# Two transformer blocks on one core: products of split float32 halves replaced by products of whole float32 tiles

## The chip, the core and the metric

The kernel runs on 1 core of one Trainium2 chip. The metric is device time in microseconds: the median of 3 runs of the kernel before is 4008.18 us (4006.51 to 4009.13). The core has a matrix engine (PE, TensorE; its weight loads are listed apart as PEld), a vector engine (DVE), a scalar engine (ACT), GpSimd (POOL), and SyncE (SP), which issues most of the transfers.

## The reference, cut to what matters

Input `x` is 256 tokens of 2048 features, with a context of another 256 tokens. Everything is float32. Two blocks of two layers each follow one another:

```python
# first block: layer 0 sliding-window attention, layer 1 latent attention
for i in range(2):
    shift, scale, gate = split(silu(c) @ ada_w[i] + ada_b[i], 3)      # also for the context
    h, hc = rmsnorm(x) * (1 + scale) + shift, rmsnorm(ctx) * (1 + scale_c) + shift_c
    o, oc = swa_mixer(h, hc, ...) if i == 0 else mla_mixer(h, hc, ...)
    x, ctx = x + gate * o, ctx + gate_c * oc                          # ctx only for i == 0
# second block: layer 0 pooling, layer 1 dilated attention, an MLP after each
for i in range(2):
    h = pool_mixer(x, ...) if i == 0 else dilated_attention(x, ...)
    x = layer_norm(ALPHA * x + h)
    x = layer_norm(ALPHA * x + relu(x @ w_up[i]) ** 2 @ w_down[i])    # 2048 -> 8192 -> 2048
```

Nearly all the arithmetic is products of the tokens with weights that are used once: 608 MB of weights, cut by the host into 580 tiles of 128 partitions x 2048 (four chunks of 128 input features by 512 output features).

## The kernel before, in words

**One product.** Weight tiles arrive through four buffers `raw`, issued by SP. ACT copies each tile to `whi` (`upper`, the copy at L953, to the type float32r) and DVE subtracts to get `wlo` (`rest`, L1347). The activations are kept split in the same way as `x_hi` and `x_lo` (`h`, `hw`, `og`, `yT`, `pT`, `oT` in other stages). For each chunk of 128 features, 128 tokens and 512 output columns, `tile_mm` (L481 to L483) issues three matmuls of 512 columns: high times high, low times high, high times low. The 128 tokens are the stationary operand (the one that PEld loads); the weights stream past it. The result therefore has tokens on the partitions.

**Turning.** A result that the next product contracts must have features on the partitions. It is copied from PSUM, turned by PE 128 by 128 against `ident` (`turn`, L533), copied out as the high half by ACT (`split`) and reduced to the low half by DVE (`lower`, L1376). In the MLP every panel of the hidden layer goes through this (`HS`, `hw_hi`, `hw_lo`).

**The modulation rows** (`ada`, 96 of the 580 tiles) have only four stationary columns of use: the condition of `x` and of the context. Of these tiles 56 run as plain float32 from `raw` (L517, one matmul per chunk, stationary `condL`), 40 as `whi` and `wlo` (L520, L521).

**Order.** Every engine's program is written out by hand in the order of the stages, mostly in loops with counters; there is no planner. Attention of one group of heads is put between the weight products of the next (`swa_step`, `mla_step`). The dilated attention (`dil_step`, L889 scores, L906 values) stands alone after each half of the qkv panels. A layer norm (`layer_norm`, `gain_bias`) normalises on ACT, applies gain and bias on DVE and POOL (L404, L406), and only then PE turns the result.

**PSUM.** Panels accumulate in banks 0 to 3, or 0 and 1 for 256 tokens; banks 4 and 5 are for turning.

Of the kernel before, what the change touches and what calls it, by code (L numbers as in the profile page):

```python
# [15 lines left out]
F32 = mybir.dt.float32  # L17
F32R = mybir.dt.float32r
I32 = mybir.dt.int32
ACT = mybir.ActivationFunctionType  # L20
ALU = mybir.AluOpType
AX = mybir.AxisListType.X

# [18 lines left out]
QBW = 384  # L42


def stages():

    table = [(("ada0_0", 4, 4, 0), ("ada0_1", 4, 4, 0), ("ada0_2", 4, 4, 0)),
             ("swa_kv", 2, 4, 4), ("swa_qg", 8, 4, 4),  # L50
             [("swa_out", 4, 4, 4), ("ada1_0", 4, 4, 0), ("ada1_1", 4, 4, 0), ("ada1_2", 4, 4, 0)],
             ("mla_cq", 1, 4, 2), ("mla_ckv", 1, 4, 4), ("mla_gate", 4, 4, 2),
             ("mla_pair", 8, 2, 6), ("mla_out", 4, 4, 2), ("pool_in", 4, 4, 2), ("pool_group", 4, 1, 2),
# [3 lines left out]
    out, tile, acc, used, direct = {}, 0, 0, 0, 0  # L57
    for run in table:
        mixed = isinstance(run, list)
        run = run if isinstance(run[0], tuple) else (run,)  # L60

        uses = {name: 0 if name == "mla_pair" else tpp - 1 for name, _, tpp, _ in run}
        tstep, ustep = sum(tpp for _, _, tpp, _ in run), sum(uses.values())
        at, used_at = tile, used
        for name, n, tpp, na in run:
            out[name] = Stage(name, n, tpp, na, at, acc, used_at, tstep, ustep, len(run) if mixed else 1, direct, tile // 4)
            at += 1 if mixed else tpp
            used_at += 1 if mixed else uses[name]
            acc += n * na
        tile += run[0][1] * tstep  # L70
        used += run[0][1] * ustep
        if run[0][0] in ("ada0_0", "swa_out"):
            direct += run[0][1] * tstep // 2
    return out, tile


class Stage:

    def __init__(self, name, n, tpp, na, tile, acc, used, tstep, ustep, kstep, before, first):
        self.kstep, self.before, self.first = kstep, before, first
        self.name, self.n, self.tpp, self.na = name, n, tpp, na
        self.tile, self.acc, self.used, self.tstep, self.ustep = tile, acc, used, tstep, ustep
        self.ada = name.startswith("ada")
        if self.ada:

            self.layer, self.sub = int(name[3]), int(name[5])

    def direct(self, k):  # L90


        return self.ada and (self.tile % 4 + k * self.kstep) % 4 >= 2

    def split(self, I, j):

        if self.ada or self.name == "swa_out":
            return 2 * I + 2 * self.first + j + 1 - self.before
        return 4 * I + j + 1 - self.before

    def row(self, b):
        return 12 * self.layer + self.sub + b * 3


def need(eng, sem, value):

    if isinstance(value, int) and value <= 0:
        return
    eng.wait_ge(sem, value)


def each(eng, lo, hi, body):

    with eng.Fori(0, hi - lo) as i:
        body(i + lo)


def col(i, n, w=PW):

    if isinstance(i, int):  # L120
        return slice(i * w, i * w + n)
    return bass.ds(i * w, n)


class Chain:


    def __init__(self, eng, sem):
        self.eng, self.sem, self.n, self.off = eng, sem, 0, 0

    def __call__(self, ins):

        self.tick(ins)
        self.wait()
# [5 lines left out]
    def wait(self):  # L140
        self.eng.wait_ge(self.sem, self.n + self.off)


def counted_loop(eng, chains, lo, hi, body, per):

    starts = [c.n for c in chains]
    with eng.Fori(0, hi - lo) as i:
        for c, n in zip(chains, per):
            c.off = i * n
        body(i + lo)  # L150
    for c, n, start in zip(chains, per, starts):
        assert c.n - start == n, [(c.n - s) for c, s in zip(chains, starts)]
        c.off, c.n = 0, start + n * (hi - lo)


def turns():


    table = [("mod0", 8), ("kT", 2), ("q0", 2), ("swa", 30), ("swa_tail", 8), ("og0", 8), ("gate0", 4),
             ("mod1", 8), ("cq", 1), ("ckv", 1), ("kpe", 1), ("mla", 32),  # L160
             ("og1", 4), ("gate1", 2), ("pool", 4), ("band", 4), ("py", 4), ("ln0", 4), ("up00", 8),
             ("up01", 8), ("ln1", 4), ("qk0", 6), ("att0", 8), ("qk1", 6), ("att1", 8), ("ao", 2),
             ("ln2", 4), ("up10", 8), ("up11", 8)]
    out, n = {}, 0
    for name, k in table:
        out[name] = n
        n += k
    return out


def halves():
# [5 lines left out]
    for name, k in table:  # L177
        out[name] = n
        n += k
# [1823 lines left out]
```

## Time and profile before

| | |
|---|---|
| median of 3 runs | 4008.18 us (4006.51 to 4009.13) |
| span of the profiled execution | 4011.2 us |
| PE busy | 3740.4 us, 93% |
| DVE busy | 1924.9 us, 48% |
| ACT busy | 1458.6 us, 36% |
| mean granted TensorE clock | 0.963 |
| moved by DMA | 633.51 MB, mean 158 GB/s |

The span runs from the first to the last instruction. It is 3.0 us above the median, so no other time of any weight lies around it. Matmuls are pipelined: the busy time of one overlaps the next, so what one costs is read from the distance between starts. PE reaches the end of the last matmul at 3987.9 us; the last layer norm and the output follow.

### The profile page before, as it was taken

How to read it: one execution, taken by the hardware profiler on the slowest of the kernel's cores; microseconds unless marked ns; L12 is line 12 of the kernel's file. 1: busy time of each engine (PE TensorE's matmuls, PEld its weight loads, DVE VectorE, ACT ScalarE, POOL GpSimd, SP SyncE). 2: the span in 40 equal slices, each digit the busy share in tenths (PEclk: the TensorE clock that was granted, in tenths of full speed). 3: DMA queues.
4: the chain of work that ended last, by engine and by line, in shares of the span. 5: the costliest groups of instructions: out<-in, count | busy, mean ns of one | idle time of the engine just before them, and what ended most of it. 6: DMA issues, size and time to landing. Idle time of an engine off the chain costs nothing.

```text
span 4011.2 us, 44663 instructions
## 1 busy us (share of the span) xinstructions
PE 3740.4 (93%) x16548; PEld 2956.3 (74%) x16548; DVE 1924.9 (48%) x2746; ACT 1458.6 (36%) x1557; POOL 51.2 (1%) x36
## 2 busy tenths in 40 slices
PE   7899999899989887999899999998989889999997
PEld 4588777666667654677788888887878778888886
DVE  4354544532255565344555445445444455444544
ACT  3222333422223433333344334334434434333433
POOL 0000000000000000000100000001000010000001
PEclk9899999999989988999999999999999999999998
DMA  8722212235534411344455555554535335555553
GB/s 345 276 76 93 74 53 74 74 147 212 218 147 147 145 57 48 116 162 168 153 183 208 189 189 187 189 189 175 187 117 184 133 134 180 209 191 187 187 189 126
DMA packets 88051, 633.51 MB, mean 158 GB/s; under 512 B 10113, under 2 KB 10886, under 8 KB 12678
## 3 DMA queue, kind: packets, MB, share of 16 engines
q1 hardware_dynamic: 84898, 614.54, 42.1%
q10 hardware_dynamic: 3046, 17.55, 1.1%
q8 instruction: 65, 1.06, 0.1%
q14 instruction: 42, 0.34, 0.0%
HBM read 629.96 MB, written 2.10 MB: 158 GB/s over the span
## 4 chain that ended last, share of the span: by engine, by line
PE 84%; DVE 6%; issue 3%; ACT 3%; DMA 2%; POOL 1%; ACTq 0%; DVEq 0%; SPq 0%; POOLq 0%
PE PS L481 23%; PE PS L483 23%; PE PS L482 23%; PE PS L533 3%; PE PS L517 3%; DMA raw<-in_weights 2%; DVE wlo L1347 2%; ACT whi L953 1%; PE PS L639 1%; PE PS L740 1%; PE PS L741 1%; PE PS L624 1%; PE PS L546 1%; PE PS L753 1%; PE PS L718 1%
## 5 line engine op out<-in xcount | busy, mean ns | idle before, releaser
L1347 DVE TENSOR_TENSOR wlo<-raw,whi 128x2048 fp32r<-128x2048 f32 (+2 forms) x524 | 1184.5, 2261 | 1693.3 <-ACT whi L953 1691.4
L953 ACT ACTIVATE whi<-raw 128x2048 fp32r<-128x2048 f32 (+2 forms) x524 | 989.9, 1890 | 1717.0 <-PE PS L483 1630.2
L481 PE MATMUL PS<-whi,x_hi 128*128 128x512 f32 x1728 | 679.7, 393 | 3.2 <-DVE X L1811 1.8
L483 PE MATMUL PS<-wlo,x_hi 128*128 128x512 f32 x1728 | 674.6, 390 | 0.0
L482 PE MATMUL PS<-whi,x_lo 128*128 128x512 f32 x1728 | 674.1, 390 | 0.0
L481 PE MATMUL PS<-whi,h_hi 128*128 128x512 f32 (+1 forms) x1120 | 451.0, 403 | 30.3 <-DVE wlo L1347 15.6
L483 PE MATMUL PS<-wlo,h_hi 128*128 128x512 f32 (+1 forms) x1120 | 434.9, 388 | 0.0
L482 PE MATMUL PS<-whi,h_lo 128*128 128x512 f32 (+1 forms) x1120 | 434.4, 388 | 0.0
L481 PE MATMUL PS<-whi,hw_hi 128*128 128x512 f32 x1024 | 399.2, 390 | 2.7 <-ACT HS L1259 2.7
L483 PE MATMUL PS<-wlo,hw_hi 128*128 128x512 f32 x1024 | 398.4, 389 | 0.0
L482 PE MATMUL PS<-whi,hw_lo 128*128 128x512 f32 x1024 | 398.4, 389 | 0.0
L481 PEld LDWEIGHTS PS<-whi,x_hi 128*128 128x128 f32 x1728 | 325.9, 189 | 70.3 <-DVE X L1811 2.6
L483 PEld LDWEIGHTS PS<-wlo,x_hi 128*128 128x128 f32 x1728 | 325.3, 188 | 68.4
L482 PEld LDWEIGHTS PS<-whi,x_lo 128*128 128x128 f32 x1728 | 325.8, 189 | 66.2
L481 PEld LDWEIGHTS PS<-whi,h_hi 128*128 128x128 f32 x1120 | 212.7, 190 | 80.2 <-issue 18.3
L482 PEld LDWEIGHTS PS<-whi,h_lo 128*128 128x128 f32 x1120 | 212.8, 190 | 43.1 <-issue 4.3
L483 PEld LDWEIGHTS PS<-wlo,h_hi 128*128 128x128 f32 x1120 | 212.2, 189 | 43.5
L481 PEld LDWEIGHTS PS<-whi,hw_hi 128*128 128x128 f32 x1024 | 192.2, 188 | 44.1 <-ACT HS L1259 4.4
L483 PEld LDWEIGHTS PS<-wlo,hw_hi 128*128 128x128 f32 x1024 | 192.2, 188 | 40.1
L482 PEld LDWEIGHTS PS<-whi,hw_lo 128*128 128x128 f32 x1024 | 192.2, 188 | 39.7
L517 PE MATMUL PS<-raw,condL 128*128 128x512 f32 x448 | 196.8, 592 | 0.0
L517 PEld LDWEIGHTS PS<-raw,condL 128*128 128x128 f32 x448 | 84.9, 190 | 96.1 <-issue 93.8
(246 smaller groups left out, 3343.0 us busy)
## 6 DMA issues: line engine op xcount, KB each, us to landing
raw<-in_weights SPq DMA_DIRECT2D x580, 1024.0 KB, 4.8
lnB<-in_ln ACTq DMA_DIRECT2D x4, 2048.0 KB, 9.2
X<-in_x SPq DMA_DIRECT2D x1, 4096.0 KB, 23.1
X<-in_x ACTq DMA_DIRECT2D x1, 4096.0 KB, 12.3
out_x<-X SPq DMA_DIRECT2D x4, 512.0 KB, 3.1
bands<-in_bands ACTq DMA_DIRECT2D x1, 1024.0 KB, 4.7
scaleB<-in_pool_scale ACTq DMA_DIRECT2D x1, 1024.0 KB, 6.8
ndm<-in_ndm ACTq DMA_DIRECT2D x1, 576.0 KB, 8.6
```

The costliest lines, as they stand in the source:

```text
L481: mm(bank, xh, wh, start=(kc == 0), stop=False)
L482: mm(bank, xl, wh, start=False, stop=False)
L483: last = mm(bank, xh, wl, start=False, stop=(kc == K - 1))
L517: last = mm(o, condL[:, kc, :].bitcast(F32), raw[:, j, c * PW:(c + 1) * PW], start=(kc == 0), stop=(kc == KC - 1))
L533: last = tr(PS[0:rows, 4 + j, n * P:(n + 1) * P], blk, ident[:])
L546: last = mm(PS[:, 7, 2 * c:2 * c + 2], adarow[:, c * P:(c + 1) * P], selcol[:], start=True, stop=True)
L624: mm(PS[:, 6, 0:keys.shape[-1]], qT[:, h, tt * P:(tt + 1) * P], keys, start=True, stop=True).then_inc(swa["s_full"], 1)
L639: last = mm(PS[:, 7, 0:HD], PTb[:, c, :], V0[:, kt, col(g, HD, HD)], start=(c == 0), stop=(c == len(tiles) - 1))
L718: mm(o, xh, wh, start=(c == 0), stop=False)
L740: mm(PS[:, 6, :], qTp[:, h, tt * P:(tt + 1) * P], kTp[:, h, :], start=True, stop=False)
L953: return f(dst, src, ACT.Copy)
L1347: v.tensor_tensor(wlo[:, j % 2, 0:w], raw[:, j, 0:w], whi[:, j % 2, 0:w], ALU.subtract).then_inc(lo_done, 1)
```

## The change

The file is rewritten. What it does, by parts:

1. **No split.** `whi`, `wlo`, all `_hi`/`_lo` tiles, `upper`, `rest`, `split` and `lower` are gone. A product is one float32 matmul per chunk, directly on the landed tile `raw` and an unsplit activation tile. The ring of weight buffers grows from 4 to 10.
2. **Two orientations.** `rows_panel` (L380) keeps 128 tokens stationary and streams 512 weight columns, as before. `cols_panel` (L403, and L638 for three panels of the latent attention's gate) makes 128 x 128 weights stationary and streams 256 tokens (512 in the first layer), so the result has features on the partitions and needs no turning. It serves the gates, the grouped pooling product, the q and k of the dilated attention and the up products of the MLPs. Attention outputs come out turned too: the values are stationary and the turned probabilities stream (L531, L681, L827).
3. **Modulation rows** all run in plain float32 with 4 stationary columns (`ada_row`, L430). Gates' rows and layer 1's rows are moved between later panels. Bias and gains are turned into columns once and applied while PSUM is emptied.
4. **Layer norm.** PE turns the normalised rows before gain and bias (`normed`); ACT and DVE apply these as columns. POOL brings gain and bias into `X` later, beside the products.
5. **Interleaving and unrolling.** Nothing is in loops. The first half's dilated attention stands between the panels of the second half's qkv. The norms of pair p+1 and the products of pair p+2 stand beside the latent attention of pair p, with 3 of its 4 gate panels. Probabilities are divided by their sum on DVE before they are turned.

The core of the diff:

```diff
-                    for c in range(nch):
-                        kc = kc0 + c
-                        wh = whi[:, j % 2, c * w:(c + 1) * w]
-                        wl = wlo[:, j % 2, c * w:(c + 1) * w]
-                        xh, xl = (x[:, kc, tt * P:(tt + 1) * P] for x in lhs)
-                        mm(bank, xh, wh, start=(kc == 0), stop=False)
-                        mm(bank, xl, wh, start=False, stop=False)
-                        last = mm(bank, xh, wl, start=False, stop=(kc == K - 1))
+            def rows_panel(key, tiles, x, banks, w=PW, nch=4, slot=None):
...
+                        for c in range(nch):
+                            kc = nch * k + c
+                            last = mm(PS[:, bank, 0:w], x(kc, t), raw[:, s, c * w:(c + 1) * w],
+                                      start=(kc == 0), stop=(kc == nch * len(tiles) - 1))
+            def cols_panel(key, tiles, x, banks, parts=1, slot=None):
...
+                        o = PS[:, bank, ch % 2 * TOK:(ch % 2 + 1) * TOK] if two else PS[:, bank, :]
+                        for c in range(4):
+                            kc = 4 * k + c
+                            last = mm(o, raw[:, s, c * PW + ch * P:c * PW + (ch + 1) * P], x(kc),
+                                      start=(kc == 0 and first), stop=(kc == 4 * len(tiles) - 1), skip_group_check=True)
-                act.wait_ge(raw_landed[j], 16 * (I + 1))
...
-                copy(whi[:, j % 2, 0:w], raw[:, j, 0:w]).then_inc(hi_done, 1)
-                v.tensor_tensor(wlo[:, j % 2, 0:w], raw[:, j, 0:w], whi[:, j % 2, 0:w],
-                                ALU.subtract).then_inc(lo_done, 1)
-                v.tensor_tensor(lo, src, hi, ALU.subtract).then_inc(tr_free[j], 1)
+            for n, T in enumerate(ring.order):
+                if n >= NR:
+                    done, value = ring.done[n - NR]
+                    sp.wait_ge(done, value)
+                w = tile_width(T)
+                sp.dma_start(raw[:, n % NR, 0:w], a["weights"][T][:, 0:w]).then_inc(landed[n % NR], 16)
+                key = ("row", layer, n)
+                b = open_bank(key, bank)
+                for k, T in enumerate(ada_tiles(layer, n)):
+                    i, s = weight(T)
+                    for c in range(4):
+                        kc = 4 * k + c
+                        last = mm(PS[0:4, b, :], condL[:, kc, :], raw[:, s, c * PW:(c + 1) * PW],
+                                  start=(kc == 0), stop=(kc == KC - 1))
+            for p in range(-2, 8):
+                for s in range(4):
+                    if p >= 0:
+                        mla_step(4 * p + s)
+                    if p + 2 < 8:
+                        for m in PAIR_AT[s]:
+                            pair_mm(p + 2, m)
+                    gate_blocks(p, s)
+                if 0 <= p + 1 < 8:
+                    pair_turn(p + 1)
+            def mlp(layer):
+                for i in range(16):
+                    cols_panel(("up", layer, i), up_tiles(layer, i), xT_all, (2 * (i % 2), 2 * (i % 2) + 1))
+                pe.wait_ge(hid_ready, 32 * (layer + 1))
+                for p in range(4):
+                    rows_panel(("down", layer, p), down_tiles(layer, p), lambda kc, t: hid[:, kc, t * P:(t + 1) * P],
+                               (4 + 2 * (p % 2), 5 + 2 * (p % 2)))
```

How it moves instructions at three places. First PE from the first layer norm of the second block on, where the MLP begins. Before, this stands in the middle of one body of the loop over up panels (`x_hi`, `x_lo` are the activations, `whi`, `wlo` the halves of a weight tile, `HS` a panel of the hidden layer):

```order
L483 MATMUL PS<-wlo,x_hi 128x512
L533 MATMUL PS<-ident,HS 128x128 x8
L481 MATMUL PS<-whi,x_hi 128x512
L482 MATMUL PS<-whi,x_lo 128x512
L483 MATMUL PS<-wlo,x_hi 128x512
```

In the changed kernel the same stretch, from the last panel of the pooling stage through the MLP to the next norm, is four rows (`xT` is the turned activation, `hid` the hidden layer, the numbers behind x are counts):

```order
L380 MATMUL PS<-raw,yT 128x512 x128
L419 MATMUL PS<-ident,X_88 128x128 x32
L403 MATMUL PS<-xT,raw 128x256 x1024
L380 MATMUL PS<-raw,hid 128x512 x512
L419 MATMUL PS<-ident,X_88 128x128 x32
```

Three matmuls of 512 columns per chunk and 128 tokens become one of 512 (down) or, for all 256 tokens and 128 of the outputs, one of 256 (up); the turnings of the hidden layer inside the panels are gone.

Second DVE in the same place. Before, from the squares of the last up panel into the first down panel:

```order
L1792 TENSOR_TENSOR HS<-HS 128x512 x2
L1347 TENSOR_TENSOR wlo<-raw,whi 128x2048 x2
L1798 TENSOR_TENSOR hw_lo<-PS,hw_hi 128x512 x2
L1347 TENSOR_TENSOR wlo<-raw,whi 128x2048 x5
L1811 SCALAR_TENSOR_TENSOR X<-X,PS 128x512 x2
```

Now the whole first MLP on DVE, between the norm's scaling of `X` and the next sums into `X`:

```order
L1581 TENSOR_SCALAR X_88<-X_88,hrs,nmr 128x512 x4
L1586 TENSOR_SCALAR xT<-PS,lncol 128x256 x8
L1595 TENSOR_TENSOR hid<-hid 128x512 x32
L1558 SCALAR_TENSOR_TENSOR X_88<-X_88,PS 128x512 x2
L1561 BN_STATS bn<-X_88 128x6 x2
```

The subtractions are gone; what is left per panel is two squares.

Third PE at the dilated attention of the first half (`qA`, `kA` queries and keys, `SA` probabilities, `VA` values). Now its steps stand between panels of the second half:

```order
L380 MATMUL PS<-raw,xT 128x512 x16
L811 MATMUL PS<-kA_140,qA_138 128x128 x3
L419 MATMUL PS<-ident,SA 128x128 x3
L827 MATMUL PS<-PTa,VA_142 128x128 x6
L380 MATMUL PS<-raw,xT 128x512 x16
L811 MATMUL PS<-kA_140,qA_138 128x256 x3
L419 MATMUL PS<-ident,SA 128x128 x6
L827 MATMUL PS<-PTa,VA_142 128x128 x3
L403 MATMUL PS<-xT,raw 128x256 x32
```

The second half's steps still stand behind one another with no weight product between them.

## Rows read from the trace of the kernel before

**Rows 1.** The page: span, and busy time of the engines.
```profile
span 4011.2 us, 44663 instructions
PE 3740.4 (93%) x16548; PEld 2956.3 (74%) x16548; DVE 1924.9 (48%) x2746; ACT 1458.6 (36%) x1557; POOL 51.2 (1%) x36
```

**Rows 2.** The page: the chain that ended last, by engine.
```profile
PE 84%; DVE 6%; issue 3%; ACT 3%; DMA 2%; POOL 1%; ACTq 0%; DVEq 0%; SPq 0%; POOLq 0%
```

**Rows 3.** Stretches: us, busy by engine (count), granted clock, DMA share, GB/s.
```profile
12.00:175.00 163.00, 137.00 (x388) 74.69 (x388) 63.00 (x44) 59.48 (x44) 0.00 (x0) 0.97 0.89 341
...
1366.00:1595.00 229.00, 184.68 (x772) 117.59 (x772) 141.35 (x478) 83.17 (x175) 0.00 (x0) 0.86 0.16 57
1971.00:2707.00 736.00, 720.25 (x3236) 596.17 (x3234) 363.96 (x248) 288.37 (x209) 12.72 (x8) 0.99 0.52 186
2707.00:3208.00 501.00, 461.27 (x2184) 384.91 (x2184) 222.18 (x221) 207.01 (x216) 12.74 (x8) 0.97 0.44 159
3988.00:4011.00 23.00, 0.00 (x0) 0.00 (x0) 15.64 (x26) 5.75 (x8) 12.84 (x8) 0.54 0.24 92
```

**Rows 4.** Line L483, first and last of its seven matmul groups: duration min/median/max.
```profile
L483 PE MATMUL PS<-wlo,x_hi x1728: 387/389/628, 1746.1 to 3811.5; 128*128 128x512 f32 x192
...
L483 PE MATMUL PS<-wlo,pT_hi x32: 387/389/398, 1849.8 to 1872.7; 128*128 128x512 f32 x32
```

**Rows 5.** Timeline of PE in an up panel: start us, duration us.
```profile
1999.98 0.39 PE L481 MATMUL PS<-whi,x_hi 128*128 128x512 f32 x1
...
2001.34 0.39 PE L481 MATMUL PS<-whi,x_hi 128*128 128x512 f32 x1
```

**Rows 6.** Plain float32 products: timeline of eight, then line L517's records.
```profile
152.33 7.03 PE L517 MATMUL PS<-raw,condL 128*128 128x512 f32 x16
...
L517 PEld LDWEIGHTS PS<-raw,condL x448: 187/190/193, 18.0 to 1139.8; 128*128 128x128 f32 x150
L517 PE MATMUL PS<-raw,condL x448: 590/592/595, 18.2 to 1140.3; 128*128 128x512 f32 x150
```

**Rows 7.** Line L740, the scores of the latent attention: its matmul records.
```profile
L740 PE MATMUL PS<-kTp,qTp x64: 590/631/1223, 1371.3 to 1620.3; 128*128 128x512 f32 x64
```

**Rows 8.** Timeline of PE in the dilated attention's first half.
```profile
2952.37 0.49 PE L533 MATMUL PS<-ident,SA 128*128 128x128 f32 x3
2952.70 1.50 PE L906 MATMUL PS<-VA,PTa 128*128 128x128 f32 x12
2954.04 0.83 PE L889 MATMUL PS<-kA,qA 128*128 128x128 f32 x6
...
2957.66 1.46 PE L889 MATMUL PS<-kA,qA 128*128 128x256 f32 x6
2958.96 0.49 PE L533 MATMUL PS<-ident,SA 128*128 128x128 f32 x3
```

**Rows 9.** Who PE waited for: us in total, times, longest us.
```profile
PE PS L533 <- POOL X L406: 40.2, 6, 12.5
PE PS L520 <- DVE wlo L1347: 35.8, 19, 12.4
PE PS L740 <- DVE mx L1678: 28.9, 9, 10.4
PE PS L481 <- DVE wlo L1347: 15.6, 7, 9.6
PE PS L533 <- ACT PTa L953: 12.6, 8, 2.1
```

**Rows 10.** Timeline of PE at the first layer norm: the first eight turnings.
```profile
1984.27 1.94 PE L533 MATMUL PS<-ident,X 128*128 128x128 f32 x8 [12.47 <-POOL X L406]
```

**Rows 11.** The page: the two splitting lines, busy us and mean ns; weight transfers.
```profile
L1347 DVE TENSOR_TENSOR wlo<-raw,whi 128x2048 fp32r<-128x2048 f32 (+2 forms) x524 | 1184.5, 2261 | 1693.3 <-ACT whi L953 1691.4
L953 ACT ACTIVATE whi<-raw 128x2048 fp32r<-128x2048 f32 (+2 forms) x524 | 989.9, 1890 | 1717.0 <-PE PS L483 1630.2
...
raw<-in_weights SPq DMA_DIRECT2D x580, 1024.0 KB, 4.8
```

More of the change, by code:

```diff
@@ L77 @@
[L77 to L102, printed above, removed]
@@ L105, in need, with ada_tiles @@
[L105 to L122, printed above, removed]
+KEYS = (P, 2 * P)
+NR = 10
+def ada_tiles(layer, n):
+    if layer == 0:
+        return [4 * n + k for k in range(4)]
+    return [88 + 16 * (n // 3) + 4 * k + 1 + n % 3 for k in range(4)]
@@ new lines, in up_tiles, with down_tiles, tile_width, __init__ @@
+def up_tiles(layer, n):
+    return panel_tiles(MLP[layer] + 64 * (n // 8), n % 8, 4)
+def down_tiles(layer, n):
+    return panel_tiles(MLP[layer] + 32, n, 8) + panel_tiles(MLP[layer] + 96, n, 8)
+def tile_width(T):
+    if CKV_TILES[0] <= T <= CKV_TILES[-1]:
+        return 4 * MLA_KVW
+    if MLA_PAIR <= T < MLA_OUT:
+        return (4 * QBW, 2 * PW)[T % 2]
+    return TW
+class Banks:
+    def __init__(self):
+        self.filled, self.given = [0] * 8, [0] * 8
+        self.at = {}
+    def take(self, key, bank, parts=1):
+        before = self.given[bank]
+        self.filled[bank] += 1
+        self.given[bank] += parts
+        assert key not in self.at, key
+        self.at[key] = (bank, self.filled[bank], self.given[bank])
+        return bank, before
@@ L1008, in _ @@
+            load(normg[:], a["normg"], consts_in)
+            load(sink[:], a["sink"], consts_in)
+            for t in range(2):
+                load(X6[:, 4 * t:4 * t + 2, :], a["x"][:, 2 * t:2 * t + 2, :], x_in)
             load(masks[:], a["masks"], swa_in_)
@@ new lines, in _ @@
+            b, v, _ = at[("gate", 0, 1, 3)]
+            act.wait_ge(bank_full[b], v)
+            load(gaterow[4:5, :], a["ada_b"][1][:, 2 * D:3 * D], bias_in)
+            for p in range(4):
+                for n in GATE1_AT.get(p, ()):
+                    gate_kept(1, n - 8)
+                for t in range(4):
+                    act.wait_ge(x_added, 4 * p + t + 1)
+                    need(act, ss_ready, 4 + 4 * p + t)
+                    f(scr1[:], X[t][:, p * PW:(p + 1) * PW], ACT.Square, accum_out=ssq1[:, t, p:p + 1]).then_inc(ss_ready, 1)
@@ new lines, in _ @@
+            act.wait_ge(rows_scaled, 1)
+            for t in range(2, 4):
+                f(X[t], X[t], ACT.Copy, scale=hrs[:, t:t + 1]).then_inc(xn_ready, 1)
+            for c in range(KC):
+                b, n, _ = at[("xt", 1, c // 2, 1)]
+                act.wait_ge(bank_full[b], n)
+                f(hc[:, c, :], PS[:, b, c % 2 * TOK:(c % 2 + 1) * TOK], ACT.Identity, bias=modB[1][:, 1, c:c + 1],
+                  scale=modA[1][:, 1, c:c + 1]).then_inc(bank_free[b], 1)
+            for t in range(2):
+                take(("cq", t), cqS[:, t, :], whole)
@@ new lines, in _, with px_kept @@
+            load(bands[:], a["bands"], bands_in)
+            for n in range(32, 35):
+                mla_step(n)
+            for p in range(4):
+                take(("gate", 1, 0, p), gateB1[:, p * PW:(p + 1) * PW], whole)
+            def px_kept(c):
+                for u in range(2):
+                    take(("px", c, u), xT[:, 4 * c + 2 * u:4 * c + 2 * u + 2, :], lambda b: PS[:, b, :].rearrange("p (c t) -> p c t", c=2))
+            for c in range(4):
+                px_kept(c)
+            b, _, v = at[("mo", 31)]
```

2449 lines of the change are left out of this document (1146 added, 1303 removed), and 3 rows, old and new, of the table table.

## The prediction

> **What bounds the kernel now.** I read the page first: PE is busy for 93% of a span of 4011.2 us, DVE for 48%, ACT for 36% [rows 1], and the chain that ended last runs over PE for 84% [rows 2]. So PE's work sets the time, and work that is taken off DVE and ACT is worth what PE waits for it, not its length. The stretches confirm it: in the first MLP, 736 us long, PE is busy for 720 at a clock of 0.99, and the transfers use half the DMA engines' time; only the first stretch is near the transfers' limit, at 341 GB/s [rows 3]. The second question is what one product costs on PE. A record's length does not tell, since records overlap; the distance between starts does. So I looked at the timeline for runs of each kind of matmul.
>
> **The price of a product.** Split: from 1999.98 to 2001.34 six matmuls start, 0.2267 us each [rows 5], and a product (128 features, 128 tokens, 512 outputs) needs three: 0.680 us. Whole float32: the kernel has it already, in the modulation rows. 56 tiles of four chunks are 224 products, and the trace has 448 records: two matmul passes per product, each with its own weight load [rows 6]. The eight products take 7.03 us in 16 passes; without the last one's length of 0.59 that is 6.44/15 = 0.429 us per pass, 0.859 per product. That this is not a peculiarity of `condL`: the latent attention's scores (8 pairs, 4 score blocks each, 32 matmuls on ordinary float32 tiles) also have 64 records [rows 7]. So unsplit products cost PE 26% more than split ones. For 256 streamed columns, six passes start from 2957.66 to 2958.96, 0.2167 us each, 0.433 per matmul; for 128 columns twelve from 2952.70 to 2954.04, 0.112; three turnings take 0.33, 0.110 each [rows 8]. These agree with 0.429 by the columns, so turning the product round (weights stationary, 256 tokens streamed) neither saves nor costs: 0.433 for 256 tokens by 128 outputs is 0.866 for the work of one 0.859.
>
> **Weights, before.** L483 runs in seven groups, of which the first has 1728 matmuls and the last 32 [rows 4]; together 4224, 64 of them of 320 columns, so 4160 full products: 4160 x 0.680 = 2829 us. The narrow latent panels and the pairs (64 products each of 320, 384 and 512 columns, by their columns) 103. Modulation: 224 x 0.859 and, for 40 split tiles, 320 x 0.2267: 265. Together 3197.
>
> **Weights, after.** Counted from the loops: 2592 products of 512 columns x 0.859 = 2227; 3136 of 256 columns x 0.433 = 1358; the narrow ones 64 x 0.859 x (0.625 + 0.75 + 1) = 131; modulation 384 x 0.859 = 330. Together 4046, **849 more**.
>
> **Turnings.** By the loops 1372 before and 879 after, since the MLPs' hidden layer, the gated outputs, q and k come out turned: 493 x 0.110 = **54 less**. Scores, values, gate rows and pooling bands keep their number of passes, some 220 us by the prices above.
>
> **What PE loses beside its passes.** Before: 4011 - 3197 - 151 - 220 = 443 us: waits, half-clock stretches, the start and the end. What changes of it:
> - The split of weights (1184.5 us on DVE, 989.9 on ACT [rows 11]) goes. Nearly all of it lay beside products; PE waited 35.8 us for it in the modulation rows and 15.6 elsewhere [rows 9]. In their place come the waits of `ada_row` for one bank: eight rows and eight turned columns in the first layer, about 1 us of copying and handing over each: 16. Net -35.
> - Layer norms: PE stands idle for 12.47 us before the first turning, mostly until POOL has applied the bias [rows 10]; three such are in the waits [rows 9]. Gain and bias now come after the turning, and no split of a tile (2.26 us each [rows 11]) stands in DVE's way between statistics and sum, so turning begins about 6 us earlier; but the first product now waits for all 32 turnings (4 x 1.94 at the half clock that the idle time leaves [rows 10]) and their emptying. Late next is that emptying. I keep 2 us each of three: -6.
> - The first half's dilated attention finds cover beside panels, the second stays bare: half of the waits there, in which PTa alone has 12.6 [rows 9]: -15.
> - The latent attention: 229 us with PE busy 184.7 at a clock of 0.86 [rows 3], 28.9 of it waits for the row maximum [rows 9]. Three gate panels (3 x 64 x 0.433 = 83 us) now stand beside the first pairs; the last two pairs have nothing beside them, and DVE's norms and division are late next there. I take -35, between 0 and -60.
> - Other small waits on splitting a turned tile: -30, between 0 and -60.
> - New: eight modulation rows of layer 1 share bank 7 with the values of the windowed attention and wait for DVE to empty it: 2 us each, between 0 and 4: +16.
> - The end: 23 us from the last product [rows 3], 6 less with gain and bias in two steps on three engines.
> Sum: -35 - 6 - 15 - 35 - 30 + 16 - 6 = **-111**.
>
> Transfers: 580 tiles of 1 MB [rows 11] at 341 GB/s [rows 3] are 1783 us, far under PE's need; a tile for 256 tokens takes PE 8 x 0.859 = 6.9 us and the transfer 3.1. In the modulation rows 3.4 against 3.1, so hardly a wait, with ten buffers.
>
> **Sum.** 4011 + 849 - 54 - 111 = 4695 for the span; the medians lie 3 below the span, so about **4690 us**, 17% slower. The two MLP stretches rise from 736 to about 900 (2 x 442 of products and the norm).
>
> [...]
> The weight load of a plain pass lasts 0.190 and the passes still start 0.429 apart [rows 6]. [...]
>
> **Rivals.**
> 1. *Float32 is cheaper than 0.429 per pass in the main products* (faster than before). The price comes from runs of 16 passes with a nearly empty stationary `condL`. At the split pass's 0.2267 for each pass the weights cost 4046 x 0.528 = 2136 and the time is about 2780. It decides from a pass of 0.357 downwards (4046 x 0.357/0.429 = 3367, where 4690 becomes 4008). For it: no long run with full weights is in the trace. Against: rows 7 and 8 give the same two passes and the same price per column on full tiles.
> 2. *Weight loads show at 256 columns.* 6272 passes; rows 8 show only six in a row. At the split pass's excess, 0.2267 - 0.2167 = 0.010 each, +63: 4755; with the whole load exposed, 0.190 each, +1192: 5880. Against: twelve passes at 128 columns keep 0.112, less than one load.
> 3. *The losses stay.* The unrolled program and the longer dependent steps (division before turning, first product after all turnings) eat what the splits gave back: 4690 + 111 + some 15 = 4815.
> 4. *The losses halve* to 220: 4585.
> 5. *No difference* would need gains of 680 us that no row has.
>
> **How the numbers follow.** Chances: the forecast 0.76 (its own range 4630 to 4760), rival 1 0.02, rival 2 0.08, rival 3 0.08, rival 4 0.05, no difference 0.01. The range for 8 in 10 reaches to rivals 3 and 4, 4580 to 4820, and leaves out rival 1 and the far end of rival 2. Less than 0.2% (8 us) can't be told from no change here. Slower by more: all but rival 1 and the fifth, 0.97; faster 0.02; same 0.01.
>
> **What would show it.** In the profile after: passes of L380 starting 0.429 apart and of L403 0.217 apart; about 4046 us of PE on `raw`; up and down panels of 27.7 and 109.9 us; DVE and ACT under a third busy; idle PE before the turnings of a norm of about 6 us, followed by products some 9 us later; the latent attention's last two pairs with the most waiting. I am wrong if a pass of either kind has another distance (rivals 1 and 2), or if PE's idle time and half clock are far from 330 us (rivals 3 and 4).

## The result, and the profile after

The changed kernel takes 4596.11 us (median of 4 runs, 4589.93 to 4597.84), the kernel before in the same comparison 4007.35 (4 runs, 4003.67 to 4009.13): ratio 1.1464, 95% interval 1.1448 to 1.1481. It is 589 us slower; the prediction was 683. The time lies near the lower end of the range for 8 in 10 (4580 to 4820) and below the forecast's own range (4630 to 4760).

The page of the changed kernel, span, busy times and chain, beside [rows 1, 2]:

```profile
span 4596.1 us, 34061 instructions
...
PE 4447.5 (97%) x14839; PEld 2596.5 (56%) x14839; DVE 583.4 (13%) x1842; ACT 421.3 (9%) x897; POOL 66.7 (1%) x56
...
PE 95%; DVE 2%; ACT 2%; issue 1%; DMA 1%; ACTq 0%; DVEq 0%
```

PE was the bound and is so even more: 95% of the chain instead of 84%. Idle time of PE (span less busy) fell from 270.8 to 148.6 us, and DVE and ACT have little left to do.

The timeline of PE through the first layer norm and MLP (start, duration, form, count, and in brackets the idle time ahead and who ended it) shows the prices; it answers to [rows 5, 6, 8, 10]:

```profile
2145.13 5.29 PE L419 MATMUL PS<-ident,X 128*128 128x128 f32 x32 [5.81 <-ACT X L1139]
2151.92 442.26 PE L403 MATMUL PS<-xT,raw 128*128 128x256 f32 x2048 [1.50 <-ACT xT L1145]
2595.60 439.73 PE L380 MATMUL PS<-raw,hid 128*128 128x512 f32 x1024 [1.41 <-DVE hid L1595]
3041.14 6.09 PE L419 MATMUL PS<-ident,X 128*128 128x128 f32 x32 [5.81 <-ACT X L1139]
```

2048 passes of 256 columns take 442.26 us, 0.216 each, and 1024 of 512 columns 439.73, 0.429 each: the two prices of the prediction, now in runs of a thousand and more with full stationary tiles. An up panel is 442.26/16 = 27.6 us (predicted 27.7), a down panel 439.73/4 = 109.9 (109.9). The idle time ahead of a norm's turnings is 5.81 us, less than half of the 12.47 of [rows 10].

Who PE waited for (us in total, times, longest), beside [rows 9]; a few smaller lines are left out:

```profile
PE PS L419 <- DMA sink<-in_sink: 18.3, 1, 18.3
PE PS L419 <- ACT X L1139: 17.4, 3, 5.8
PE PS L419 <- ACT X L1025: 10.4, 1, 10.4
PE PS L430 <- ACT arow L885: 9.6, 4, 7.4
PE PS L403 <- ACT qA L885: 7.5, 2, 4.0
PE PS L669 <- ACT qpT L885: 7.1, 8, 0.9
PE PS L419 <- DVE QP L1482: 6.4, 2, 5.7
PE PS L419 <- ACT PTa L885: 6.2, 4, 2.6
PE PS L443 <- DVE GT L1367: 5.0, 3, 1.7
...
PE PS L430 <- DVE GT L1367: 4.4, 6, 1.0
PE PS L380 <- ACT kA L885: 4.1, 2, 3.5
PE PS L403 <- ACT VA L885: 3.5, 1, 3.5
```

The waits for `wlo` (35.8 and 15.6) are gone, and of that for the row maximum in the latent attention (28.9) 0.3 is left. New and not in the sum are the 10.4 for `X` at L1025, ahead of the second layer, and three lines in the dilated attention: qA, kA and VA, together 15.1 us.

Stretches of the changed kernel (us, busy of PE, PEld, DVE, ACT, POOL with counts, granted clock, DMA share, GB/s), beside [rows 3]:

```profile
2140.00:3036.00 896.00, 887.29 (x3104) 588.53 (x3104) 40.72 (x77) 25.84 (x44) 19.98 (x16) 1.00 0.43 153
...
1500.00:1860.00 360.00, 343.92 (x1268) 198.74 (x1267) 118.97 (x425) 91.23 (x186) 0.00 (x0) 0.97 0.26 93
...
4575.00:4596.00 21.00, 0.00 (x0) 0.00 (x0) 16.73 (x30) 1.52 (x2) 6.55 (x4) 0.59 0.26 100
```

A norm with its MLP takes 896 us instead of 736, with PE busy for 887. The latent attention's stretch runs at 0.97 (before 0.86). Over the span the mean granted clock rose from 0.963 to 0.989. In both traces it is at 1.00 or at 0.50: the stretches at 0.50, added up, are 294 us before and 103 after, and outside them it reads 1.00. From the rounded means, the time at this lower level is 2 x (1 - mean) x span: about 297 us before, 101 after.

By the prediction's own prices PE lost 443 us beside its passes before, and 4596 - 4046 - 97 - 220 = 233 after. So 210 went where 111 were forecast. Idle time is 122 of them. The lower clock level is most of the rest: counted in the two traces, PE is busy for 197 us of it before and for 65 after. Six passes of 256 columns take 2.93 us there (at 2934.24 in the kernel before, granted clock 0.50) and 1.46 at 1.00 [rows 8], so half of that time is lost: 98 us before, 32 after, by this estimate 66 less. The experiments ask which part of the sum is wrong: the price of a product, the worth of the splits, or the worth of the new order.

### The profile page after: what moved, and what is told of

It reads as the page before. It is cut to its first block, busy times and chain, and to the rows that moved or that the text cites. A ratio compares the mean times of both kernels' runs of the same rounds, so it can differ in the third digit from the quotient of the medians.

```text
span 4596.1 us, 34061 instructions
## 1 busy us (share of the span) xinstructions
PE 4447.5 (97%) x14839; PEld 2596.5 (56%) x14839; DVE 583.4 (13%) x1842; ACT 421.3 (9%) x897; POOL 66.7 (1%) x56
## 4 chain that ended last, share of the span: by engine, by line
PE 95%; DVE 2%; ACT 2%; issue 1%; DMA 1%; ACTq 0%; DVEq 0%
PE PS L380 45%; PE PS L403 33%; PE PS L430 6%; PE PS L622 2%; PE PS L638 2%; PE PS L419 2%; PE PS L561 1%; PE PS L519 1%; PE PS L531 1%; PE PS L670 1%; PE PS L669 1%; DMA X<-in_x 1%; PE PS L681 1%; PE PS L443 0%; PE PS L811 0%
## 5 line engine op out<-in xcount | busy, mean ns | idle before, releaser
L403 PE MATMUL PS<-xT,raw 128*128 128x256 f32 x5632 | 1224.4, 380 | 15.5 <-ACT qA L885 7.5
L403 PEld LDWEIGHTS PS<-xT,raw 128*128 128x128 f32 x5632 | 1073.6, 191 | 165.2 <-issue 18.7
L380 PE MATMUL PS<-raw,hid 128*128 128x512 f32 x2048 | 879.5, 592 | 2.8 <-DVE hid L1595 2.8
L380 PEld LDWEIGHTS PS<-raw,hid 128*128 128x128 f32 x2048 | 389.0, 190 | 492.5 <-issue 488.9
L380 PE MATMUL PS<-raw,h 128*128 128x512 f32 (+1 forms) x960 | 398.8, 572 | 1.5 <-ACT h L1029 1.5
L380 PE MATMUL PS<-raw,GT 128*128 128x512 f32 x768 | 333.9, 596 | 0.5 <-DVE GT L1367 0.5
L430 PE MATMUL PS<-raw,condL 128*4 128x512 f32 x640 | 281.3, 598 | 14.0 <-ACT arow L885 9.6
L380 PEld LDWEIGHTS PS<-raw,h 128*128 128x128 f32 x960 | 179.9, 190 | 201.5 <-issue 191.5
L380 PE MATMUL PS<-raw,xT 128*128 128x512 f32 x640 | 279.3, 597 | 5.2 <-ACT kA L885 4.1
L403 PE MATMUL PS<-h,raw 128*128 128x512 f32 (+1 forms) x640 | 258.0, 558 | 0.0
L380 PEld LDWEIGHTS PS<-raw,GT 128*128 128x128 f32 x768 | 145.8, 191 | 186.9 <-issue 186.3
L380 PEld LDWEIGHTS PS<-raw,xT 128*128 128x128 f32 x640 | 122.1, 192 | 155.4 <-issue 155.2
L403 PEld LDWEIGHTS PS<-h,raw 128*128 128x128 f32 x640 | 120.8, 193 | 115.6 <-issue 112.1
L430 PEld LDWEIGHTS PS<-raw,condL 128*4 128x4 f32 x640 | 54.4, 87 | 233.1 <-issue 214.2
L380 PE MATMUL PS<-raw,yT 128*128 128x512 f32 x256 | 110.1, 592 | 1.2 <-ACT yT L1118 1.2
L638 PE MATMUL PS<-h,raw 128*128 128x256 f32 x384 | 86.8, 379 | 0.0
L380 PEld LDWEIGHTS PS<-raw,yT 128*128 128x128 f32 x256 | 48.6, 190 | 62.4 <-issue 62.4
L638 PEld LDWEIGHTS PS<-h,raw 128*128 128x128 f32 x384 | 73.0, 190 | 18.9 <-issue 8.6
```

The costliest lines, as they stand in the source:

```text
L380: last = mm(PS[:, bank, 0:w], x(kc, t), raw[:, s, c * w:(c + 1) * w], start=(kc == 0), stop=(kc == nch * len(tiles) - 1))
L403: last = mm(o, raw[:, s, c * PW + ch * P:c * PW + (ch + 1) * P], x(kc), start=(kc == 0 and first), stop=(kc == 4 * len(tiles) - 1), skip_g ...
L430: last = mm(PS[0:4, b, :], condL[:, kc, :], raw[:, s, c * PW:(c + 1) * PW], start=(kc == 0), stop=(kc == KC - 1))
L638: last = mm(PS[:, 2 + ch // 2, ch % 2 * TOK:(ch % 2 + 1) * TOK], raw[:, s, c * PW + ch * P:c * PW + (ch + 1) * P], hx[:, 4 * k + c, :], st ...
```

## Experiments: a ladder from one kernel to the other

Intervals of differences below are those of two ratios put together (half-widths added in squares), times 4008.

**Price alone: whole products in the kernel before.**

```diff
-                        mm(bank, xh, wh, start=(kc == 0), stop=False)
-                        mm(bank, xl, wh, start=False, stop=False)
-                        last = mm(bank, xh, wl, start=False, stop=(kc == K - 1))
+                        last = mm(bank, xh.bitcast(F32), wh.bitcast(F32), start=(kc == 0), stop=(kc == K - 1))
```

(and the same in `pair_mm`)

> The kernel before, in which the three split passes of each product of the matrix stages are one whole float32 product on the high halves (the low halves are left out of the products); everything else, the splitting of weights and activations too, is as before. Theory 1 (the prices of the prediction are right, and its miss is all in the losses): 4160 full products and 152 worth of narrow ones rise from 0.680 to 0.859 us, 4312 x 0.179 = +772 us, less up to 60 because splits keep up with slower products more easily: 4720 to 4780. Theory 2 (a product on full tiles costs less than priced, by the 94 us that are missing, over 4000 products): +680, about 4690 or less, with pass distances below 0.429.

Measured: 4755.97 us, ratio 1.1867 (1.1848 to 1.1887): +748 (740 to 756). Theory 1. In its timeline an up panel is one row, at 0.429 a pass:

```profile
2322.73 27.63 PE L481 MATMUL PS<-whi,x_hi 128*128 128x512 f32 x64
2350.20 1.04 PE L531 MATMUL PS<-ident,HS 128*128 128x128 f32 x8
2351.07 27.63 PE L481 MATMUL PS<-whi,x_hi 128*128 128x512 f32 x64
```

The float32 side of the price is right. The difference comes out 24 us below 4312 x 0.179 = 772. By the two pages PE's idle time accounts for 21 of them: it falls from 270.8 to 249.8 us (span 4755.2, PE busy 4505.4). The two waits for `wlo` of [rows 9] are 29.1 and 9.6 here: splits hide more easily behind longer products, as the expectation allowed.

**Splits alone, and both.** The first of these kernels is the one before with small splits, the second adds the edit above.

```diff
-                w = width(I, j, w)
+                w = first_two(I, j)        # TW for the first two tiles, then 32
                 copy(whi[:, j % 2, 0:w], raw[:, j, 0:w]).then_inc(hi_done, 1)
...
-                w = width(I, j, w)
+                w = first_two(I, j)
                 v.tensor_tensor(wlo[:, j % 2, 0:w], raw[:, j, 0:w], whi[:, j % 2, 0:w],
```

> The kernel before, in which ACT's and DVE's split of a weight tile covers 32 columns instead of up to 2048 (the first two tiles alone are split whole), so that the products run on old weights; every wait and every product is as before. It prices what the splitting of weights cost PE. Theory 1 (the prediction's terms: 35 + 16 in the modulation rows and 15 to 30 elsewhere): -50 to -90 us, 3920 to 3960. Theory 2 (splitting also caused the half-clock stretches and the slow handovers, so that most of the fall of the losses of 250 us hangs on it): -120 to -250. Theory 3 (it was hidden): within -15.

> Both edits at once: the kernel before with whole float32 products and splits of 32 columns. What then still separates it from the changed kernel is the order of the work, the kinds of panels and the modulation rows. Theory 1 (the two effects add): the first edit's time less the second one's gain, 4640 to 4730, and the changed kernel's 4596 is 40 to 130 below it by its order (turnings -54, modulation +65, norms, interleaved attention). Theory 2 (all of the gain in losses comes from dropping splits): about 4600.

Measured: 3906.53 us, ratio 0.9748 (0.9732 to 0.9764), -101 (-107 to -95); and 4663.04 us, ratio 1.1633 (1.1613 to 1.1652), 94 (83 to 105) below the kernel with the price edit alone. So the effects add, and splitting the weights cost PE about 95 us, just above the upper end of theory 1 and below theory 2. PE's waits in the kernel with small splits, beside [rows 9]:

```profile
PE PS L536 <- POOL X L409: 33.9, 6, 10.4
PE PS L523 <- DVE wlo L1350: 18.0, 2, 12.2
PE PS L743 <- DVE mx L1681: 13.7, 9, 9.7
```

Waits that carry another name fall with the splits: for the row maximum from 28.9 to 13.7, for POOL in the norms from 40.2 to 33.9. The split, on ACT or DVE, had stood in front of them. And the mean granted clock is 0.973 instead of 0.963: 211 us at the lower level instead of 297. The page shows both parts of the gain:

```profile
span 3903.2 us, 44663 instructions
PE 3707.1 (95%) x16548; PEld 2943.4 (75%) x16548; DVE 851.7 (22%) x2746; ACT 600.6 (15%) x1557; POOL 51.2 (1%) x36
```

With the same 16548 records of PE as in [rows 1], PE is idle for 196.1 us instead of 270.8, 75 less, and busy for 33 less (108 together between these two profiled executions). A third of the gain lies where no wait of [rows 9] names a split, in the latent attention. From its first score to its last product with the values, the kernel before (first row) and the one with small splits (second row) show:

```profile
1371.00:1627.00 256.00, 208.17 (x888) 130.49 (x888) 147.21 (x516) 92.97 (x198) 0.00 (x0) 0.88 0.14 50
...
1324.00:1545.00 221.00, 190.15 (x888) 122.11 (x886) 130.09 (x517) 78.54 (x196) 0.00 (x0) 0.95 0.17 58
```

As many matmul records, 888, take 35 us less: 17 less idle, 18 less busy at a higher granted clock.

**Orientation of the up panels** in the changed kernel:

```diff
-                    cols_panel(("up", layer, i), up_tiles(layer, i), xT_all, (2 * (i % 2), 2 * (i % 2) + 1))
+                    rows_panel(("up", layer, i), up_tiles(layer, i), xT_x, (2 * (i % 2), 2 * (i % 2) + 1))
```

> The changed kernel, in which the MLPs' up panels keep the tokens stationary and stream 512 outputs (as the down panels do) instead of keeping the weights stationary and streaming 256 tokens; the hidden layer then stands unturned, so the down products work on other numbers, at the same count and shape. 4096 passes of 256 columns become 2048 of 512. Theory 1 (a pass is priced by its columns alone): 4096 x 0.216 = 885 against 2048 x 0.429 = 879, so -6 us, 4586 to 4594. Theory 2 (the weight load of a 256-column pass shows): -40 us or far more.

Measured: 4589.24 us, ratio 1.1444 (1.1425 to 1.1463): 7 us below by the medians, an interval that includes 0. Its row for the first MLP's up panels, against 442.26 above:

```profile
2149.54 439.70 PE L380 MATMUL PS<-raw,xT 128*128 128x512 f32 x1024 [1.46 <-ACT xT L1145]
```

2.6 us less in an MLP. Theory 1 stands and theory 2, the second rival of the prediction, falls: twice as many weight loads cost 2.6 us at most. In the changed kernel the 4096 loads of 128 x 128 weights, 0.19 us each, are hidden in passes that start 0.216 apart.

## Experiments: what the new order is worth

**Dilated attention, first half: bare, or earlier among the panels.** Bare, all steps of half 0 stand between the two halves' panels (PE's part of the edit; ACT's order follows it):

```diff
-                        cols_panel(("qkv", hf, i), tiles, xT_all, (0, 1), slot=dil_slot(hf, 1))
+                        cols_panel(("qkv", hf, i), tiles, xT_all, (0, 1), slot=None)
...
+                if hf == 0:
+                    for n in range(DIL_STEPS):
+                        dil_step(0, n)
```

> The changed kernel, in which the eleven attention steps of the first half all stand between the first half's and the second half's panels instead of among the second half's panels; the work is the same. Theory 1 (the prediction: standing beside panels hides 15 us of the first half's waits): +15 us. Theory 2 (the cover is given back, since ACT runs a step ahead of emptying the panel's banks: in the changed kernel's trace the interleaved half loses some 25 us beside its passes, 15.7 of it in four waits for ACT, and the bare half 14): -11 us.

Earlier:

```diff
-DIL_AT = {7 + 8 * n: n for n in range(DIL_STEPS)}
+DIL_AT = {4 + 8 * n: n for n in range(DIL_STEPS)}
```

> The changed kernel with the first half's attention steps three slots earlier among the panels (4, 12, 20, ... instead of 7, 15, 23, ...), so that no step stands right ahead of a panel's emptying on ACT. Theory 1 (the four waits of 4.37 and 3 x 3.79 us for qA, kA and VA come from ACT's place in the step): -11 to -16 us. Theory 2 (they come from the panel's emptying itself): within -3.

Measured: bare 4584.74 us, ratio 1.1442 (1.1426 to 1.1457), its 5 runs all below those of the changed kernel, the difference -9 (-18 to 0). Earlier 4573.74 us, 1.1411 (1.1396 to 1.1427): -21 (-30 to -12). So the interleaving as it was placed did not hide 15 us; it cost some 10, and three slots earlier it gains. The changed kernel's timeline shows why, and also why the gain exceeds the 15.1 us of waits:

```profile
3311.41 13.98 PE L403 MATMUL PS<-xT,raw 128*128 128x256 f32 x64
3325.22 1.46 PE L811 MATMUL PS<-kA,qA 128*128 128x256 f32 x6
3330.67 16.78 PE L403 MATMUL PS<-xT,raw 128*128 128x256 f32 x64 [3.99 <-ACT qA L885]
...
3362.10 1.46 PE L811 MATMUL PS<-kA,qA 128*128 128x256 f32 x6
3363.39 0.82 PE L419 MATMUL PS<-ident,SA 128*128 128x128 f32 x6
3364.05 0.83 PE L827 MATMUL PS<-PTa,VA 128*128 128x128 f32 x6
3368.40 16.63 PE L380 MATMUL PS<-raw,xT 128*128 128x512 f32 x32 [3.52 <-ACT kA L885]
...
3387.20 13.90 PE L380 MATMUL PS<-raw,xT 128*128 128x512 f32 x32
```

A step at slot 15 stands behind a panel's last block. On ACT it comes ahead of the emptying of that panel's banks 0 and 1, which the next panel opens; PE stops for 3.5 to 4 us, four times. And the 64 passes behind such a stop take 16.78 us instead of 13.98, the 32 passes 16.63 instead of 13.90. The stretch right behind the stop and a later one have this granted clock (the last three figures are clock, DMA share, GB/s):

```profile
3331.00:3334.00 3.00, 3.00 (x8) 2.38 (x8) 0.00 (x0) 0.01 (x1) 0.00 (x0) 0.50 0.00 0
...
3348.50:3362.00 13.50, 13.50 (x64) 11.90 (x63) 1.74 (x6) 1.14 (x4) 0.00 (x0) 1.00 0.43 152
```

The four stops are 3.99 + 3 x 3.52 = 14.6 us idle, and 2.80 + 2.73 + 2 x 1.76 = 9.1 by the rows of the four groups behind them (the last two take 15.74): 23.6, against 22.4 by the medians. With the earlier slots every whole group of 64 passes takes 13.98 again. Counted from the traces as idle time plus half of the busy time at the lower level, the first half loses 16.9 us in the kernel before, 24.0 in the changed one, 11.9 bare and 0.1 with the earlier slots: the cover works, but not where it was put. The gain is above the theory's 11 to 16, since that left out the half-clock passes.

**Latent attention: gate panels ahead of the pairs instead of among them** (PE's order; their banks and ACT's part move with it).

```diff
+            for j in range(1, 4):
+                for blk in range(16):
+                    gate_block(j, blk)
             PAIR_AT = ((0, 1), (2,), (3,), (4, 5))
...
-                    gate_blocks(p, s)
```

> The changed kernel with the three gate panels of the latent layer ahead of the pairs instead of among them; same products, the panels take turns on two pairs of banks. Theory 1 (the prediction's term: they cover waits of 35 us): +25 to +40 us, in waits alone. Theory 2 (idle time among the pairs also brings the clock down, as in the kernel before, where this stretch ran at 0.86): +45 to +65, a third of it from passes at the half clock, with some 40 to 60 us more of half-clock time than the changed kernel's 105.

Measured: 4603.77 us, ratio 1.1489 (1.1473 to 1.1505): +10 (1 to 19), 7.7 by the medians, its runs all above the changed kernel's. Both theories fall: the cover is worth about a quarter of the 35 us, by the interval 19 at most, and the mean clock is 0.989 with and without it.

**Layer norms: gain and bias ahead of the turning**, as in the kernel before; and the same with VectorE's emptying between its gains and biases instead of behind them.

```diff
-                        pe.wait_ge(hat[t], 4 * number + c + 1)
+                        pe.wait_ge(x_done[t], 4 * number + c + 1)
...
+                    dve.wait_ge(hat[0], 4 * number + c + 1)
+                    x = X[0][:, c * PW:(c + 1) * PW]
+                    C(v.tensor_tensor(x, x, lnB[:, 0, c * PW:(c + 1) * PW], ALU.mult))
+                    v.tensor_tensor(x, x, lnB[:, 1, c * PW:(c + 1) * PW], ALU.add).then_inc(x_done[0], 1)
+                    if c:                       # in the second of the two kernels
+                        emptied(number, c - 1)
```

> The changed kernel, in which the first three layer norms apply gain and bias ahead of the turning, as the kernel before did (VectorE on one half of the tokens, GpSimd on the other), instead of when the turned banks are emptied; the emptying copies. Theory 1 (the prediction's term: 2 us for each of three norms, because the wait moves from the turning to the emptying): +6 us. Theory 2 (first turning 3 us later, last one 6 us later by GpSimd's eight operations of 1.27 us, and the products wait for the last): +15 to +22 us.

> The kernel of label e7_norm_first (gain and bias ahead of the turning, 41 us slower than the changed kernel), but VectorE empties the banks of a chunk between its gains and biases, as the kernel before did, instead of behind all of them; in e7 PE waited 10.4 us for banks that VectorE had not yet emptied. Theory 1 (the price of the order is GpSimd's and VectorE's two operations ahead of each turning, 6.3 us a norm by the first turning at +12.74 instead of +6.40): +20 to +30 us against the changed kernel, 4616 to 4626. Theory 2 (e7's 41 us were mostly the emptying's place): +5 to +12.

Measured: 4637.18 us, ratio 1.1571 (1.1555 to 1.1587), +43 (34 to 52); the second 4624.97 us, 1.1541 (1.1521 to 1.1562), +31 (20 to 41). The first is above both its theories, the second fits its theory 1. PE at the first norm, first kernel:

```profile
2147.23 1.97 PE L419 MATMUL PS<-ident,X 128*128 128x128 f32 x8 [12.15 <-DVE X L1588]
2150.58 1.97 PE L419 MATMUL PS<-ident,X 128*128 128x128 f32 x8 [1.38 <-DVE X L1588]
2156.01 3.65 PE L419 MATMUL PS<-ident,X 128*128 128x128 f32 x16 [3.46 <-DVE xT L1593]
2160.71 19.64 PE L403 MATMUL PS<-xT,raw 128*128 128x256 f32 x82 [1.05 <-ACT xT L885]
```

The first turning waits 12.15 us instead of 5.81, and each later group waits again. The second kernel takes the `xT` wait away and is 12 us faster. So the new order saves some 10 us at each norm of the changed kernel. The 2 us of the prediction are against the kernel before, where the old order cost less, since its products began between the turnings. Counted from the traces as above, each of the first three norms loses 16 to 17 us in the kernel before, 14 to 15 with small splits and 9 to 10 in the changed kernel: about 8 less from before to changed, 2 of them by the splits. The rest was not tried by itself on the kernel before.

**The same norm in the kernel before, lightened:** VectorE takes the first of GpSimd's four chunks.

```diff
-                for c in range(4):
+                for c in range(1, 4):
                     gain_bias(pool, nc.gpsimd, 1, number, c)
...
                     gain_bias(dve, v, 0, number, c)
+                    if c == 0:
+                        gain_bias(dve, v, 1, number, 0)
```

> The kernel before, in which VectorE instead of GpSimd applies gain and bias to the first of four chunks of the second 128 tokens in each layer norm; same result. Theory 1 (the first turning waits for GpSimd's two operations of 1.27 us, which VectorE does in 1.4 in all, and the last one for GpSimd's chain, now 3 chunks): 1 to 3 us less in each of four norms, -4 to -12 us, 3996 to 4004. Theory 2 (VectorE's own chunks and the split of a tile come later by the same): within -2.

Measured: 4006.19 us (11 runs), ratio 0.9992 (0.9983 to 1.0001). No difference can be told: theory 2, or the lower end of theory 1.

## Experiments: the number of passes

If the passes are the price, fewer must be the gain, until something else ends last.

```diff
-                        mm(bank, xh, wh, start=(kc == 0), stop=False)
-                        mm(bank, xl, wh, start=False, stop=False)
-                        last = mm(bank, xh, wl, start=False, stop=(kc == K - 1))
+                        last = mm(bank, xh, wh, start=(kc == 0), stop=(kc == K - 1))
```

> The kernel before, in which each product of the matrix stages is one split pass, the high halves alone (the two passes with low halves are left out, so the result is less exact); the splitting is as before. It asks what the number of passes is worth. Theory 1 (another bound takes over: in stages of 256 tokens a tile takes PE 8 x 0.2267 = 1.8 us, its transfer 3.1 by 341 GB/s and its split 2.26 on VectorE): 580 transfers are 1783 us, and with the stretches that load nothing 2200 to 2600. Theory 2 (PE stays the bound): 4008 - 4312 x 0.4533 = 2053.

Measured: 2875.74 us, ratio 0.7175 (0.7164 to 0.7186); above both theories. Its chain by engine and line, and PE's longest waits:

```profile
PE 35%; DVE 31%; ACT 18%; issue 10%; DMA 4%; POOL 1%; ACTq 1%; DVEq 0%; SPq 0%; POOLq 0%
PE PS L481 19%; DVE wlo L1343 18%; ACT whi L949 14%; DMA raw<-in_weights 4%; PE PS L515 4%; PE PS L531 3%; PE PS L736 1%; DVE tmod L1431 1%; PE PS L737 1%; PE PS L637 1%; PE PS L749 1%; DVE nt L1384 1%; DVE nt L1385 1%; DVE hrs L1386 1%; PE PS L622 1%
```

```profile
PE PS L481 <- DVE wlo L1343: 483.0, 334, 12.7
PE PS L531 <- POOL X L406: 41.8, 6, 13.1
```

The split of a tile, 1.89 us on ACT and then 2.26 on DVE over two buffers, is now a step of the chain: what [rows 11] show as hidden work was hidden by three passes a product; with one pass its two operations hold 32% of the chain. The last kernel leaves DVE's part out where nothing reads it:

```diff
-                w = width(I, j, w)
+                w = width(I, j, w) if whole else 32        # whole: the first layer and its modulation
                 v.tensor_tensor(wlo[:, j % 2, 0:w], raw[:, j, 0:w], whi[:, j % 2, 0:w],
```

> The kernel with the high halves alone (label e8_high_only, 2876 us), in which VectorE's part of the split covers 32 columns in the stages after the first layer, where no product reads the low half of a weight any more; the result is the same as that kernel's. Theory 1 (the split's chain of 1.89 us on ACT and 2.26 on VectorE over two buffers had become the bound: PE waited 483 us for it in the products): the transfers bound next, 3.1 us a tile, and the time falls by 300 to 600, to 2300 to 2580. Theory 2 (the waits move to ACT's copy and the transfers): less than 150 off.

Measured: 2470.15 us, ratio 0.6167 (0.6156 to 0.6177); 406 less, theory 1. Transfers of weights are now 20% of the chain. From 1200 to 2400 us it moves 332 GB/s on average, but 420 in the last 240 us of that, with the DMA engines' share at 1.01:

```profile
1200.00:2400.00 1200.00, 971.68 (x4192) 707.92 (x4192) 364.39 (x1015) 896.89 (x784) 38.22 (x24) 0.94 0.81 332
...
2160.00:2400.00 240.00, 203.55 (x857) 148.62 (x856) 58.94 (x158) 202.15 (x147) 0.00 (x0) 0.99 1.01 420
```

So the 341 GB/s of [rows 3], which the prediction took as the transfers' limit, are not one.

This version beats both kernels, but it pays with exactness: it computes the main products from high halves alone. With all three passes on the right weights, no version here is measurably faster than the kernel before.

## Why the prediction was right, and where it was not

Put in the order of the ladder, the prediction's terms and the measurements are:

| step | predicted | measured |
|---|---|---|
| products whole instead of split, in the old order | +772 | +748 |
| splitting of weights away | -51 | -94 |
| everything else: panels, turnings, modulation, order | -37 | -68 (-78 to -58) |
| from before to changed | +684 | +586 |

(-51 are the prediction's waits for `wlo`; -37 is the rest of its sum: +12 for the panels' count and +65 for the modulation rows, which with 772 make its 849, then -54, +16, -6, -15, -35, -30, +16, -6.)

- *Direction and mechanism:* right. PE was the bound, and a whole float32 product costs two passes of 0.429; the runs of 1024 and 2048 passes and the first experiment show it. The first two rivals fall. *Transfers* went as forecast: PE's only wait for one is the first, for constants. That the rate taken for their limit was too low (341 GB/s, where 420 were reached) changes nothing here.
- *The step that failed is the sum of the losses, -111.* About 210 went, and the fourth rival (losses halve, 4585, chance 0.05) is what happened. The time is in the range because the range was drawn out to that rival. The 210 are 122 of idle time, 66 of passes at the lower clock level (the estimate above) and a remainder of 22, by which the passes came cheaper than the 795 (849 less 54) of the sum. That the idle time alone is near the 111 is luck: its terms miss in both directions, as below.
- *Its largest part: "Nearly all of it lay beside products"* of the split. The rule used was to add up the waits whose releaser is `wlo`. The small-split kernels show twice that, because the split also stood in front of the row maximum (28.9 to 13.7) and of the norms (40.2 to 33.9), and because time at the lower clock level fell along with the waits: 86 us less of it in that one edit (297 to 211). Of the gain 75 us were idle time and 33 shorter passes, and 35 of the two together lie in the latent attention, where no wait named a split.
- *Left out: the clock.* The sum took waits at their idle length. In the dilated attention, 14.6 us of idle time cost 23.6. The mean clock from 0.963 to 0.989 is 196 us less at the lower level. PE is busy in 132 of these, worth 66 us by the estimate above, a term that the sum put at nothing.
- *Price:* 24 us of the 772 did not come. Idle time that went is 21 of them, so they belong to the losses and not to the passes. Smaller things are left: by the clock's count the passes rose by 757, and half-clock time took 8 back.
- *Norms, -6:* mis-sized; about 8 us at each of three is some 23. The idle time ahead of the turning fell by 6.7 us as forecast ("about 6"), but what follows ("Late next is that emptying") was taken to eat two thirds of it, and it did not: the first product starts 6.8 us after the first turning, where 9 were expected, and 13 to 14 after the last product's start, against 24 to 26 at the first norm of the two kernels with the old order.
- *Dilated attention, -15:* wrong sign for the cover as it was placed. The first half interleaved cost about 10 us more than bare, and three slots earlier about 20 less than as placed. By the count above the two halves together lose 34.6 us before and 35.1 in the changed kernel: nothing of the 15 came.
- *Latent attention, -35:* the stretch did gain (clock 0.97, the waits for the maximum down from 28.9 to 0.3), but the cover that the prediction named is worth 8 to 10 of it. The splits' going alone is worth 35 in this stretch of the kernel before, and it took half of the wait for the maximum: the term's size was right by luck, for another reason than the one given. What took the other half, a third buffer for scores or a second for turned probabilities among them, was not tried.
- *Bank 7, +16:* 9.4 by the rows of waits (5.0 and 4.4). *Modulation rows, +16:* 9.6 (`arow`). *The end, -6:* 2 (21 us after the last product instead of 23). *The start* was not in the sum and is 6 us later: the first matmul stands behind constants (18.3) instead of a weight tile.

## What to carry to other kernels

Price a product by the distance between starts in the trace, times the passes that the records count: here a whole float32 product was two passes of 0.429 us [rows 6]. When a change takes work off an engine beside the bound, don't value it by the waits that name it alone (51 us here); take the work out in one run (94 us here), since it can also stand in front of waits that carry other names, as it did here. Count passes at the lower clock level as a loss of their own, beside idle time: 9.1 us beside 14.6 at the four stops of the dilated attention. Before work is put among panels, see on each engine what the step goes ahead of: here the attention steps placed in front of the emptying of a panel's banks cost about 9 us more than the bare ones.

## What the runs showed of the hardware

In the first half's dilated attention of the changed kernel, four stops of PE of 3.52 to 3.99 us were each followed by a stretch at granted clock 0.50: it reads 0.50 from 3331.0 to 3334.0 us and from 3368.4 to 3373.0, 0.72 from 3407.2 to 3408.7 and 0.50 from there to 3410.0, 0.53 from 3445.3 to 3448.3. The groups of passes behind the stops took 1.76 to 2.80 us more than the same groups without one (13.98 and 13.90). In the first MLP of the changed kernel, float32 passes with 128 x 128 weights stationary and 256 columns ran 0.216 us apart, 2048 in a row, each with a load of 0.19 us; with tokens stationary the same work, in half as many passes and loads, took 2.6 us less than the 442. One core's transfers reached 420 GB/s over 240 us, in the kernel with one pass a product and no low halves.
